# Two projection tiles between any two bursts of small products in the levels of a gated delta layer

## The edit

Eight tiles a level stay eight tiles a level, but stand elsewhere: at level 1 four behind each half of p; at levels 2 to 6 two behind each half of p and two behind each half of px. In level 2 of groups 1 to 3 the two tiles behind a half of px stand among the sums of two heads, one tile behind a head's two sums, and the two waits of the head sums on values and keys come behind px of half 0. On DVE, in group 3 alone, `taken(F + 3)` moves from the end of level 3 to the end of level 2.

```diff
-        def head_sums(hg, fill):
+        def head_sums(hg, fill, heads=range(HG)):
             pe.wait_ge(g.hq, hg + 1)
-            for t in range(HG):
+            for t in heads:
                 for a in range(2):
                     mm = pe.matmul(k.ps[:, 6, 2 * t + a:2 * t + a + 1], sq[:, t, a * P:(a + 1) * P], k.ones[:, 0:1], start=True, stop=True)
                     if t == HG - 1 and a == 1:
                         mm.then_inc(g.hs, 1)
-                    some(fill, 1)
+                some(fill, 1)
...
                     mm.then_inc(g.p, 1)
+                    some(fill, KT // 4 if l > 1 else KT // 2)
                 if l > 1:
                     for a in range(2):
...
                         mm.then_inc(g.px, 1)
-                if hg and l == 2:
-                    pe.wait_ge(g.vc, U + 2)
-                    pe.wait_ge(g.kc, U + 2)
-                    head_sums(hg - 1, fill)
-                else:
-                    some(fill, KT)
+                        if hg and l == 2:
+                            if a == 0:
+                                pe.wait_ge(g.vc, U + 2)
+                                pe.wait_ge(g.kc, U + 2)
+                            head_sums(hg - 1, fill, range(2 * a, 2 * a + 2))
+                        else:
+                            some(fill, KT // 4)
                 if hg and l == 5:
                     head_rows(hg - 1)
...
-                if more or l < 4:
+                if more or l < 3:
                     taken(F + l)
+                if not more and l == 2:
+                    taken(F + 3)
```

## What the kernel has to compute

```python
def chunk_gated_delta_rule(q, k, v, g, beta):
    ...
    a_strict = jnp.where(strict, jnp.einsum('bnhid,bnhjd->bnhij', k_beta, kc) * decay, 0.0)
    lhs = a_strict + jnp.eye(GDN_CHUNK, dtype=f32)
    u = lax.linalg.triangular_solve(lhs, vc * bch[..., None], left_side=True,
                                    lower=True, unit_diagonal=True)
    w = lax.linalg.triangular_solve(lhs, k_beta * jnp.exp(gc)[..., None], left_side=True,
                                    lower=True, unit_diagonal=True)
    ...
```

## Baseline

| what | value |
|---|---|
| median of three runs | 2555.15 us |
| lowest and highest | 2544.57 and 2558.47 us |
| the profiled execution | 2576.32 us |
| its span, first to last instruction | 2574.5 us |
| mean granted TensorE clock in it | 0.951 |
| PE busy | 2407.4 us (94%) |
| DVE, ACT, POOL busy | 1579.5, 1170.4, 773.3 us |

### Profiler output for the unedited kernel

The page is one execution under the profiler, slowest core; times in us unless marked ns, Lnnn a source line. Parts: engine busy times, 40 slices in busy tenths (PEclk is TensorE's granted clock), DMA queues, the critical chain, the costliest instruction groups (busy, mean ns, idle before and its releaser), DMA issues.

```text
span 2574.5 us, 54893 instructions
## 1 busy us (share of the span) xinstructions
PE 2407.4 (94%) x21962; PEld 2309.3 (90%) x21962; DVE 1579.5 (61%) x2778; ACT 1170.4 (45%) x1907; POOL 773.3 (30%) x675
## 2 busy tenths in 40 slices
PE   8999798999999999999999998999997899988998
PEld 7999687999978998899999987789997888988998
DVE  3779587566623665666576678746666454535665
ACT  3534454534445665444343455544344345434343
POOL 1330388100077554200000057640004455454000
PEclk9999699999999999999999999999997889989999
DMA  4575200465546443455355543335542212222652
GB/s 167 191 204 176 79 1 1 131 196 180 168 140 183 136 130 103 146 185 182 100 173 178 188 143 130 107 115 188 174 147 75 76 60 84 75 68 99 197 186 91
DMA packets 103295, 344.48 MB, mean 134 GB/s; under 512 B 16336, under 2 KB 22000, under 8 KB 102592
## 3 DMA queue, kind: packets, MB, share of 16 engines
q1 hardware_dynamic: 102560, 340.66, 41.0%
q0 software_dynamic: 544, 1.12, 0.3%
HBM read 340.56 MB, written 1.16 MB: 133 GB/s over the span
## 4 chain that ended last, share of the span: by engine, by line
PE 67%; DVE 8%; ACT 4%; issue 3%; POOL 0%; SPq 0%; DMA 0%; DVEq 0%; ACTq 0%; POOLq 0%
PE ps L164 19%; PE ps L165 18%; PE ps L166 18%; PE ps L1422 1%; ACT hi L102 1%; DVE rg_xc L2299 1%; PE ps L289 1%; PE ps L1412 1%; PE ps L2835 1%; DVE dr_aq L3201 1%; PE ps L2888 1%; PE ps L2839 0%; DVE reciprocal_root L356 0%; PE ps L2881 0%; DVE h_low L328 0%
## 5 line engine op out<-in xcount | busy, mean ns | idle before, releaser
L164 PE MATMUL ps<-h_high,hi 128*128 128x256 f32 x3384 | 998.9, 295 | 49.0 <-DVE h_low L328 28.6
L165 PE MATMUL ps<-h_low,hi 128*128 128x256 f32 x3384 | 974.3, 288 | 0.0
L166 PE MATMUL ps<-h_high,lo 128*128 128x256 f32 x3384 | 973.6, 288 | 0.0
L102 ACT ACTIVATE hi<-raw 128x1024 fp32r<-128x1024 f32 x623 | 648.0, 1052 | 372.4 <-PE ps L166 371.5
L164 PEld LDWEIGHTS ps<-h_high,hi 128*128 128x128 f32 x3384 | 666.1, 197 | 68.9 <-DVE h_low L328 33.3
L165 PEld LDWEIGHTS ps<-h_low,hi 128*128 128x128 f32 x3384 | 666.6, 197 | 1.2 <-issue 0.6
L166 PEld LDWEIGHTS ps<-h_high,lo 128*128 128x128 f32 x3384 | 666.1, 197 | 0.0
L124 DVE TENSOR_TENSOR lo<-raw,hi 128x1024 fp32r<-128x1024 f32 x425 | 512.8, 1223 | 210.9 <-ACT hi L102 210.2
L141 POOL TENSOR_TENSOR lo<-raw,hi 128x512 fp32r<-128x512 f32 x384 | 496.6, 1319 | 344.1 <-ACT hi L102 343.9
L164 PE MATMUL ps<-hidden_high,hi 128*128 128x256 f32 x1088 | 307.1, 282 | 3.6 <-DVE lo L124 2.2
L165 PE MATMUL ps<-hidden_low,hi 128*128 128x256 f32 x1088 | 308.7, 284 | 0.0
(11 more groups left out here) (461 smaller groups left out, 3462.3 us busy)
## 6 DMA issues: line engine op xcount, KB each, us to landing
raw<-in_weights SPq DMA_DIRECT2D x623, 512.0 KB, 3.6
at_bias<-bias_group SPq DMA_DIRECT2D x64, 64.0 KB, 2.8
s_bn<-in_s_bn SPq DMA_DIRECT2D x4, 512.0 KB, 4.7
consts<-in_consts SPq DMA_DIRECT2D x1, 1506.5 KB, 8.0
x<-in_x SPq DMA_DIRECT2D x1, 1024.0 KB, 4.9
s_cT<-in_s_b SPq DMA_DIRECT2D x1, 1024.0 KB, 7.3
s_cw<-in_s_c SPq DMA_DIRECT2D x1, 1024.0 KB, 9.3
s_cT<-s_rows POOLq DMA_DIRECT2D x16, 64.0 KB, 8.4
```

What stands on the lines that cost most here:

```text
L102: act.activation(k.hi[:, item % CUT, :], k.raw[:, item % RAW, :], ACT.Copy).then_inc(k.item_rounded, 1)
L164: pe.matmul(out, wh, xh, start=start, stop=False, **more)
L165: pe.matmul(out, wh, xl, start=False, stop=False, **more)
L166: return pe.matmul(out, wl, xh, start=False, stop=stop, **more)
```

## Expected

PE, 94% busy, was taken as the bound, losing time to stalls and a lowered clock. Terms -2.8 - 1.8 - 1.5 + 3 + 18.5 - 2.3 - 5.4 = +7.7 us, put on the 2555.15 median: 2563 us, range 2540 to 2587.

## On the chip

New time over old: 1.0044, so close to no change.

The changed kernel takes 2570.62 us in the median of 20 runs (2559.1 to 2582.44), the kernel before, in 20 runs beside it, 2558.59. One of those 20 runs took 5364 us; the ratio leaves it out. The ratio is 1.0044, with a 95% interval of 1.0029 to 1.0058: slower, by some 12 us where +7.7 was forecast. That is less than the 0.5% that I had called tellable, but the interval does tell it from no change. The profiled execution took 2571.22 us, its span is 2569.4, its mean clock 0.964.

A forecast was written before the change was run, and what follows sets the result against it.

The forecast's parts named there:

- The waits: Sign in groups 0 to 2: PE waits for DVE's convolution about five times a group, 1.5 to 2.5 us each.
- (1): PE, each level: the same 24 fill matmuls in four pairs of tiles make 5.89 us, +0.60 us a level.
- (2): Groups 0 to 2: the moved read wait closes a loop through DVE's subtraction and convolution, 7.66 us a level, PE standing 1.77.
- The head rows: Groups 1 and 2: the head rows were to hide in the wait of level 6; no size of their own.
- (3): Group 3: no loop; waits for ACT's copy and the gate go, issue time falls, alternations cost; -2.3 us before the clock.
- (6): Clock: new stalls lower it half the time in groups 0 to 2, +18.5 us; group 3 recovers half its loss, -5.4 us.
- (4): Groups 0 to 2: issue stalls remain between px halves with one pair between, 1 us a group, +3 us.
- waits with a clock above 0.9: Sign in groups 0 to 2: if convolution waits come with a clock above 0.9, the clock step is wrong; about 0.75 expected.
- instructions stay the bound: Rival: instruction supply, 4.3 us a block, limits PE even when bursts are spread; +9 us, 2572 us, chance 0.08.
- the clock stays at 1.2 GHz: Rival: clock stays low through groups 0 to 2, no unbroken row restoring it; +32 us, 2587 us, chance 0.22.
- the clock holds: Rival: clock stays at 2.4 GHz, no clock cost in groups 0 to 2; -16 us, 2539 us, chance 0.16.

The follow-up runs named there:

- lag: Changed kernel with one eight-tile item issued behind the levels instead of ahead in groups 0 to 2, so tiles wait for an item read a level earlier; 2544.70 us, 0.9949.
- conv_more: Changed kernel with the first convolution step on DVE done twice for the six items read within each group's levels, same result; 2583.35 us, ratio 1.0095.
- after_shift: Changed kernel with the first half of p in level 1 of group 0 issued twice, 64 instructions more; 2565.82 us, ratio 1.0042.
- g3: Kernel before with the change made in group 3 alone, groups 0 to 2 keeping their rows of eight tiles; 2555.72 us, ratio 0.999.
- px: Changed kernel with no tiles behind p from level 2 on and four, not two, behind each half of px; 2548.42 us, ratio 0.9955.

## Afterwards

### Why the prediction was right, and where its sizes were off

The mechanism in groups 0 to 2 was right and is shown: `lag` removes the wait and 26 us with it; `conv_more` lengthens the loop and the time follows; `after_shift` moves the block ends and leaves both alone; `g3`, which has no loop, shows no loss. The waits came as often as forecast, 15 in three groups, with eight of them within the 1.5 to 2.5 us named and the rest between 0.65 and 4.23. That the sum came within some 4 us of the time is luck, as its terms show.

**(1) More alternations**: 5.89 us worked out; in `lag` 5.76 to 6.14 without the issue stalls.

**(2) The loop**: 7.55, 7.73 and 7.77 us at full clock for 7.66, 8.45 for 8.26 with the head sums, 5.12 for 5.10 at level 1. The head rows did hide, as forecast, though only just. DVE's queue around level 5 in group 2 of the changed kernel, with the head rows and the next tile on PE (timeline):

```profile
2197.99 0.29 DVE L3224 TENSOR_TENSOR dr_x<-dr_x,ps 128x128 f32<-128x128 f32 x1 [0.42 <-PE ps L2840]
...
2199.65 2.05 PE L2706 MATMUL ps<-consts,hn_var 128*128 128x128 f32 x16 [0.80 <-DVE hn_var L3143]
...
2201.66 0.48 DVE L3095 SCALAR_TENSOR_TENSOR gdn_v<-conv_in,vec,ps 128x256 f32<-128x256 f32 x1
...
2202.19 0.39 PE L164 MATMUL ps<-h_high,hi 128*128 128x256 f32 x1
```

PE is busy with them and then with p of level 6 until 2202.07, yet the tile starts at 2202.19, 0.05 us after the convolution ends (2201.66 + 0.48): DVE set the time. That level's 10.12 in place of 8.65 is PE's half at a lower clock: from 2192.07 to 2197.95 it took 5.88 us where the same steps came to 4.65, and DVE's part 0.2 more.

**(3) and (6) in group 3**: -7.7 us forecast from 48.7, to 41.0. The changed kernel took 43.0, and the kernel before in its second profile 42.8. I had sized a gain on a group that was slow in the one profile at hand; `g3`, at 0.999, does not show it, and 7.7 us are the very edge of its interval. Putting the execution's 21 us above the median back at the end, as a constant, did not help: some 9 of them lay in these groups, and 6 in group 3, so they were no constant beside the change.

**(4) Stalls left in groups 0 to 2**: +3 us taken, 0.3 measured. The other 1.9 of the 2.2 us are one stall in group 3, which ended at 2274.03. The 4.3 us for a block were too long as well: in `px`, from one stall to the next, a block takes 3.6 to 3.7.

**(6) The clock in groups 0 to 2**: half of the time at 1.2 GHz was taken, and 12.3 us on a group wholly at it, or 12.3 / (42.9 + 12.3) = 0.22 us for each us spent there. The windows' 0.78, 0.89 and 0.96 are 44, 22 and 8% of their times, 35.6 us of 141.5, a quarter. Over the three groups that is a mean clock of 0.87 where about 0.75 was forecast; by the prediction's own sign, waits with a clock above 0.9, step (6) was wrong for group 2. But such a us costs more than I took. Level 3 of group 0 took 8.87 us with 38% of it, 3.4 us, at half clock, 1.2 over 7.66; level 5 of group 2 had 1.2 over on PE for 3.4 us as well, and level 1 of group 0 had 2.05 over 5.10 for 5.7 us. That is 0.36 us each, and by this estimate 12.8 us for 35.6, in place of 18.5. Nor does each stall lower the clock: behind the wait of 1.72 us that ended at 1993.95 the level has 0.81, but the windows of group 2 from 2176.57 and 2184.30, behind waits of 0.82 and 1.86, have 1.00. The rule of the Trainium skill that I weighed (page "TensorE: Matmul & The Clock Gate", section "Why this matters for your kernels") has the clock fall only after idle gaps longer than these waits. Those levels of group 2 agree with it; level 3 of group 0, and level 5 of group 2 at 0.83 behind a wait of 1.71, do not. The one wait that was longer, 4.23 us, has level 1 of group 0 at 0.60 behind it.

The sum by its terms: 126.9 at full clock for groups 0 to 2 (41.1 + 42.9 + 42.9), 12.8 for the clock and 0.3 of stalls are 140.0, against 141.5 measured; 1.5 stay unplaced. The forecast had 148.4 there (126.9 + 18.5 + 3), 6.9 too long, and 41.0 for group 3's 43.0, 2.0 too short: 189.4 for 184.5, so 4.9 too long. The base was 8.9 too long in the profile it was read from, the other way in the difference: 7.7 - 4.9 + 8.9 = 11.7 us. So the size came out some 4 us off because two errors stood against each other, and within the first of them the clock's share was taken too large and its price too small. The rival "instructions stay the bound" fell with "issue" at 2.2 us; "the clock stays at 1.2 GHz" at a quarter of the time (the clock came back without an unbroken row of eight tiles), and "the clock holds" is nearest in group 2, at 0.96.

What stays open: why a shift of 64 instructions also raises the clock of groups 0 and 1, why one block end stops PE and another does not, and whether pairs gain in group 3. Without the lag and the shift, pairs cost 0.44%; with the lag they gain 0.5% at one alignment and 0.3% at the other, where rows of eight gain 0.5%. Which order is better apart from the alignment, these runs do not tell.

### What to carry to other kernels

When filler work is spread to cover one wait, look up what its first instruction waits for and what that producer itself waits for; if the answer comes back to the burst just spread, the filler closes a loop, and one more item of lag opens it again. Before a reorder is credited with half a per cent, run the old kernel with a few instructions added ahead of it, since the place of the code can be worth as much. Take a second profile of the kernel before when a gain is sized on one stretch of it.

### What the hardware showed that I had not expected

PE's issue stalls stand at a fixed spacing of 256 of its instructions and end 1.2 to 1.6 us after a packet of 16384 bytes of the instruction queue lands (0.85 us in one of 133), and 64 instructions that do no useful work, put far ahead, made the kernel faster by 0.51% [0.31, 0.71]. Two profiles of one kernel, 2576.32 and 2561.21 us, differed by 5.9 us in one group of 43, with a clock of 0.75 in one and 0.92 in the other.
